# A two-layer decoder step on one core: a rebuilt first stage, a wider first step of the second layer, and the last norm's squares moved

### Which function is being tuned?

```python
def swiglu(h, w_gu, w_down):
    g, u = jnp.split(h @ w_gu, 2, axis=-1)
    return (jax.nn.silu(g) * u) @ w_down

def moe(h, w_router, w_gu, w_down):
    logits = (h @ w_router).astype(jnp.float32)
    top_v, top_i = lax.top_k(logits, TOP_K)
    top_w = jax.nn.softmax(top_v, axis=-1)
    gates = jnp.sum(jax.nn.one_hot(top_i, N_EXPERTS, dtype=jnp.float32) * top_w[..., None], axis=-2)
    gates = gates.astype(h.dtype)
    out = jnp.zeros_like(h)
    for e in range(N_EXPERTS):
        out = out + gates[:, e:e + 1] * swiglu(h, w_gu[e], w_down[e])
    return out

def mixer(xn, conv_buf, ret_state, pos, w_in, conv_w, w_conv_out, w_ret_out, w_o, log_gamma):
    b, T, _ = xn.shape
    z = xn @ w_in
    cuts = [D_CONV, 2 * D_CONV, 3 * D_CONV,
            3 * D_CONV + D_RET, 3 * D_CONV + 2 * D_RET, 3 * D_CONV + 3 * D_RET, 3 * D_CONV + 4 * D_RET,
            3 * D_CONV + 4 * D_RET + D_MODEL]
    cb, cc, ch, q, k, v, g, ga, gr = jnp.split(z, cuts, axis=-1)
    conv_out, new_buf = short_conv(cc * ch, conv_buf, conv_w)
    a = (cb * conv_out) @ w_conv_out
    q = rope(q.reshape(b, T, RET_HEADS, RET_DK).astype(jnp.float32), pos)
    k = rope(k.reshape(b, T, RET_HEADS, RET_DK).astype(jnp.float32), pos) * (RET_DK ** -0.5)
    v = v.reshape(b, T, RET_HEADS, RET_DV).astype(jnp.float32)
    o, new_state = retention(q, k, v, ret_state.astype(jnp.float32), log_gamma)
    mu = jnp.mean(o, axis=-1, keepdims=True)
    var = jnp.mean(jnp.square(o - mu), axis=-1, keepdims=True)
    o = ((o - mu) * lax.rsqrt(var + EPS)).reshape(b, T, RET_HEADS * RET_DV)
    r = (jax.nn.silu(g.astype(jnp.float32)) * o).astype(xn.dtype) @ w_ret_out
    m = jax.nn.sigmoid(ga) * a + jax.nn.sigmoid(gr) * r
    return m @ w_o, new_buf, new_state

def rms_norm(x, g):
    x32 = x.astype(jnp.float32)
    y = x32 * lax.rsqrt(jnp.mean(x32 * x32, axis=-1, keepdims=True) + EPS) * g.astype(jnp.float32)
    return y.astype(x.dtype)
...
    for i in range(DEPTH):
        mix, nb, ns = mixer(rms_norm(x, norm_mix_g[i]), conv_bufs[i], ret_states[i], pos,
                            w_in[i], conv_w[i], w_conv_out[i], w_ret_out[i], w_o[i], log_gamma)
        new_bufs.append(nb)
        new_states.append(ns)
        x = x + mix
        hn = rms_norm(x, norm_ffn_g[i])
        if i % 2 == 0:
            f = swiglu(hn, w_dense_gu[i // 2], w_dense_down[i // 2])
        else:
            f = moe(hn.reshape(b * T, D), w_router[i // 2], w_exp_gu[i // 2],
                    w_exp_down[i // 2]).reshape(b, T, D)
        x = x + f
        gate = jax.nn.sigmoid(rms_norm(x, norm_ple_g[i]) @ w_ple_gate[i])
        x = x + gate * (p[i] @ w_ple[i])
    return rms_norm(x, norm_final_g), jnp.stack(new_bufs), jnp.stack(new_states)
```

### What was edited?

Beginning: the prompt rows are loaded in two halves of 512 features, the first weight chunk is issued behind the arrival of the identity, and the second behind the second half. VectorE fills a tile with zeros, and TensorE runs six matmuls on it ahead of the first transpose. VectorE copies four tiles of `x` before its first split. ScalarE casts the first weight chunk after four tiles of `xh` instead of six, then squares all 8 tiles, and GpSimd only adds them; VectorE's squares and the second `stat` matmul are gone, and `stat` stands behind the high passes of the second chunk.

Border: the first two `w_in` chunks of layer 1 do k 0 to 5 of four tiles, then `stat`, then k 6 and 7 of the four; two more PSUM banks are used, and the rest of `w_in` is straight code on TensorE instead of a loop. One cast of ScalarE stands earlier in its queue, the squares of tiles 4 and 5 later.

End: ScalarE's scaled copy of a tile stands ahead of its square, and VectorE makes one addition of the last sum of squares that GpSimd did. In the expert layer `rows_of(0)` stands behind two casts of VectorE.

```diff
@@ -365,13 +365,14 @@
         sgate = sb("sgate", [128, 1])
         eps_done, pprod = sem("eps_done"), sem("pprod")
+        in_x2, warm_ready, sum_done = sem("in_x2"), sem("warm_ready"), sem("sum_done")
         sqr_done, xg_done = sem("sqr_done"), sem("xg_done")
-        SQR = {3: 0, 5: 8, 6: 16}
+        SQR = {0: 0, 3: 8, 5: 16, 6: 24}
         scrt = scr[:, :].rearrange("p (t c) -> p t c", c=T)
 
         def sq_tile(norm, j):
 
-            return (pgt if norm == 5 else scrt)[:, j, :]
+            return (pgt if norm in (0, 5) else scrt)[:, j, :]
 
         def xg_tile(j):
@@ -393,11 +394,12 @@
         PG0, IN1 = TB[0]["pg"], TB[1]["in"]
         IN_BANK.update({PG0 + 3 + i: 4 + i for i in range(4)})
-        IN_BANK.update({PG0 + 7: PG0 % RING, IN1: 4, IN1 + 1: 5})
+        IN_BANK.update({PG0 + 7: PG0 % RING, IN1: 4, IN1 + 1: 5, IN1 + 4: 6, IN1 + 5: 7})
         IN_BANK.update({TB[l]["o"] + i: 4 + i for l in range(DEPTH) for i in range(2)})
 
         FREE_AFTER = {PG0 + 3 + i: None for i in range(4)}
-        FREE_AFTER.update({PG0 + 7: PG0 + 1, IN1: PG0 + 4, IN1 + 1: PG0 + 5, IN1 + 2: PG0 + 2, IN1 + 3: PG0 + 3})
+        FREE_AFTER.update({PG0 + 7: PG0 + 1, IN1: PG0 + 4, IN1 + 1: PG0 + 5, IN1 + 2: PG0 + 2, IN1 + 3: PG0 + 3,
+                           IN1 + 4: PG0 + 6, IN1 + 5: PG0 + 7})
         FREE_AFTER.update({TB[l]["o"] + i: None for l in range(DEPTH) for i in range(2)})
@@ -483,7 +485,10 @@
             xs = A["x_sample"].rearrange("b t f -> (b t) f")
             sp.dma_start(xtok[0:NB, 2, :], xs).then_inc(in_x, 16)
-            sp.dma_start(xtok[:, 0:2, :], xp.rearrange("(i p) f -> p i f", p=128)).then_inc(in_x, 16)
+            sp.dma_start(xtok[:, 0:2, 0:512], xp.rearrange("(i p) f -> p i f", p=128)[:, :, 0:512]).then_inc(in_x, 16)
+            sp.dma_start(xtok[:, 0:2, 512:1024],
+                         xp.rearrange("(i p) f -> p i f", p=128)[:, :, 512:1024]).then_inc(in_x2, 16)
+            sp.wait_ge(in_id, 16)
 
             def rows(w, nk):
@@ -493,6 +498,8 @@
                 if l == 0:
                     for i in range(14):
+                        if i == 1:
+                            sp.wait_ge(in_x2, 16)
                         if 2 <= i < RAW:
                             sp.wait_ge(raw_landed[i - 2], 16)
@@ -566,12 +573,11 @@
             def squares(norm):
 
-                tiles = 5 if norm == 0 else KT
+                tiles = KT
                 for j in range(tiles):
                     pool.wait_ge(*x_at(norm, j))
                     if j == 0:
-                        if norm > 0:
-                            pool.wait_ge(stat_ready, turn_of(norm))
+                        pool.wait_ge(stat_ready, turn_of(norm))
                         link(pool.tensor_tensor(sacc[:, :], x[:, 0, :], x[:, 0, :], ALU.mult))
                     else:
@@ -584,10 +590,10 @@
             def sums(norm):
 
-                tiles = 7 if norm == 6 else KT
+                tiles = 6 if norm == 6 else KT
                 for j in range(1, tiles):
                     pool.wait_ge(sqr_done, SQR[norm] + j + 1)
-                    if j == 1:
+                    if j == 1 and norm > 0:
                         pool.wait_ge(stat_ready, turn_of(norm))
                     first = sq_tile(norm, 0) if j == 1 else sacc[:, :]
@@ -601,7 +607,7 @@
             pool.memset(ub[:, :, 0:2], 0.0).then_inc(pad_done, 1)
             pool.wait_ge(pad_done, 1)
-            squares(0)
+            sums(0)
             for i in range(2):
                 pool.dma_start(ptok[:, i, :].rearrange("p (l f) -> p l f", l=2), pp[TT * i:TT * i + TT]).then_inc(in_p, 16)
@@ -781,9 +787,10 @@
             def final_tile(j):
 
-                square(6, j)
+                act.wait_ge(*x_at(6, j))
                 nc.scalar.activation(xg_tile(j), x[:, j, :], ACT.Copy,
                                      scale=vec[:, GAIN[6] + j:GAIN[6] + j + 1]).then_inc(xg_done, 1)
+                square(6, j)
 
             if last:
@@ -802,16 +809,19 @@
                 if i > 0:
                     split_x(3, (2 * i - 2, 2 * i - 1))
-                if i == 3:
-                    cast(b["pg"] + i + AHEAD, turns)
-                if i > 0:
+                if 0 < i < 3:
                     square(3, 2 * i - 2)
                     square(3, 2 * i - 1)
+                if i == 2:
+                    cast(b["pg"] + 3 + AHEAD, turns)
                 sigmoid(2 * i)
+            square(3, 4)
+            square(3, 5)
             sigmoid(7)
             split_x(3, (6, 7))
             square(3, 6)
             square(3, 7)
+            cast(CB[1]["in"] + AHEAD)
@@ -1013,14 +1023,17 @@
             act.wait_ge(eps_done, 1)
             act.wait_ge(tile_taken, 1)
-            split_x(0, range(0, 6))
+            split_x(0, range(0, 4))
             cast(0)
-            split_x(0, range(6, 8))
+            split_x(0, range(4, 8))
             cast(1)
+            for j in range(KT):
+                square(0, j)
             for l in range(DEPTH):
                 b, t = CB[l], TB[l]
                 mixn = NORM_OF["in", l]
-                cast(b["in"] + AHEAD)
+                if l == 0:
+                    cast(b["in"] + AHEAD)
                 root(mixn)
                 for i in range(1, 14):
@@ -1219,6 +1232,9 @@
                 add(6)
                 add(7)
+                dve.wait_ge(sq_ready, 7)
+                dve.wait_ge(sqr_done, SQR[6] + 7)
+                v.tensor_tensor(nwt[:, :], sacc[:, :], sq_tile(6, 6), ALU.add).then_inc(sum_done, 1)
                 return
             for i in range(4):
@@ -1234,14 +1250,14 @@
                 if i == 3:
                     cast(b["pg"] + i + AHEAD, turns)
+            mine(7)
             add(6)
-            mine(7)
             add(7)
             split_x(24, 3, 6)
...
 
 
-        def moe_dve(dve, v, cast, recip, take, split_x, link, n_chain, newton, more_squares):
+        def moe_dve(dve, v, cast, recip, take, split_x, link, n_chain, newton):
             b = CB[1]["ffn"]
@@ -1476,9 +1492,9 @@
             cast(CB[1]["pw"] + AHEAD)
             rescale(0)
-            rows_of(0)
             cast(b + AHEAD)
             cast(b + 1 + AHEAD)
+            rows_of(0)
             n = dve.value_load(passes[0:1, 0:1], min_val=1, max_val=3)
             most = dve.value_load(passes[0:1, 1:2], min_val=NE - 2, max_val=ITEMS - 2)
@@ -1539,17 +1555,6 @@
                     v.scalar_tensor_tensor(y, ms, 1.5, y, ALU.add, ALU.mult).then_inc(last, 1)
 
-            def more_squares():
-
-                v.tensor_tensor(nwt[:, :], x[:, 5, :], x[:, 5, :], ALU.mult).then_inc(dve_chain, 1)
-                n_chain[0] += 1
-                for j in (6, 7):
-                    link(v.tensor_tensor(sq_root[:, :], x[:, j, :], x[:, j, :], ALU.mult))
-                    ins = v.tensor_tensor(nwt[:, :], nwt[:, :], sq_root[:, :], ALU.add)
-                    if j == 6:
-                        link(ins)
-                ins.then_inc(sq2_ready, 1)
-
             def recip(norm):
                 k = turn_of(norm)
@@ -1565,6 +1570,7 @@
 
 
+            v.memset(sq[:, :], 0.0).then_inc(warm_ready, 1)
             v.memset(epsb[:, :], EPS).then_inc(eps_done, 1)
             dve.wait_ge(tile_ready, 1)
@@ -1576,16 +1582,15 @@
                 dve.wait_ge(tile_ready, 2 + j)
                 v.tensor_copy(x[:, j, :], PS[:, (1 + j) % RING, 0:T]).then_inc(tile_taken, 1)
-                if j >= 2:
-                    first_split(j - 2)
-            first_split(6)
-            first_split(7)
+                if j > 3:
+                    first_split(j - 4)
+            for j in range(4, KT):
+                first_split(j)
             dve.wait_ge(tile_ready, 10)
             v.tensor_copy(vec[:, 56:80], PS[:, 9 % RING, 128:152]).then_inc(dve_chain, 1)
...
             v.tensor_copy(cst[:, :, :, :].rearrange("p l k c -> p (l k c)"), PS[:, 9 % RING, 0:128]).then_inc(tile_taken, 1)
             cast(0)
-            more_squares()
             cast(1)
@@ -1755,7 +1760,7 @@
                     ple_dve(dve, v, cast, recip, take, split_x, 0)
                 else:
-                    moe_dve(dve, v, cast, recip, take, split_x, link, n_chain, newton, more_squares)
+                    moe_dve(dve, v, cast, recip, take, split_x, link, n_chain, newton)
 
             dve.wait_ge(root_ready, 6)
@@ -2167,6 +2172,33 @@
                 some(1, (6, 7)).then_inc(tile_ready, 1)
 
+            def two_late(c, p, each, norm):
+
+                outs = [free(p + n) for n in range(4)]
+
+                def some(n, ks, begins=False):
+
+                    cc, h = c + n // 2, n % 2
+                    for k in ks:
+                        if n == 0:
+                            pe.wait_ge(each[0], each[1][k])
+                        at = k * 256 + h * 128
+                        ins = three(outs[n], whi[:, cc % CAST, at:at + 128], wlo[:, cc % CAST, at:at + 128],
```

(46 more changed lines are left out.)

### Where does the old version spend its time?

One profiled execution on the slowest core, in us unless ns is written; L12 is line 12 of the kernel. 1 busy time (PEld: TensorE's weight loads), 2 busy tenths in 40 slices (PEclk: granted clock), 3 DMA queues, 4 the chain that ended last, 5 costly groups with the idle time before them and its releaser, 6 DMA issues.

```text
span 1739.2 us, 27478 instructions
## 1 busy us (share of the span) xinstructions
PE 1709.8 (98%) x10405; PEld 1523.9 (88%) x10405; DVE 1406.3 (81%) x1291; ACT 1082.3 (62%) x913; POOL 188.2 (11%) x172
## 2 busy tenths in 40 slices
PE   8999999999989999999999999999999999999997
PEld 7999999999989999888888888888888888888887
DVE  6786766566686867798888988888888888889987
ACT  4345454434553455677777777777777777777766
POOL 2112310000221122430000000000000000000002
PEclk9999999999999999999999999999999999999998
DMA  9655555655565554599999999999999999999990
GB/s 303 224 183 167 168 178 162 198 184 150 192 187 177 182 175 160 162 360 389 375 388 387 357 387 370 360 393 371 368 385 362 378 387 353 383 380 387 348 325 26
DMA packets 281101, 494.35 MB, mean 284 GB/s; under 512 B 8424, under 2 KB 127416, under 8 KB 281028
## 3 DMA queue, kind: packets, MB, share of 16 engines
q1 hardware_dynamic: 274816, 473.03, 76.7%
q0 software_dynamic: 6000, 20.15, 4.3%
q10 hardware_dynamic: 212, 0.14, 0.0%
HBM read 481.58 MB, written 11.71 MB: 284 GB/s over the span
## 4 chain that ended last, share of the span: by engine, by line
PE 91%; DVE 6%; ACT 2%; issue 1%; DMA 0%; POOL 0%; DVEq 0%; SPq 0%; ACTq 0%; POOLq 0%
PE PS L1904 12%; PE PS L1908 12%; PE PS L1907 12%; PE PS L2125 11%; PE PS L2128 10%; PE PS L2129 10%; PE PS L1924 6%; PE PS L1927 6%; PE PS L1928 6%; DVE wlo L1523 2%; PE PS L1942 1%; ACT whi L983 1%; PE PS L2336 1%; DVE xl L1530 0%; PE PS L1893 0%
## 5 line engine op out<-in xcount | busy, mean ns | idle before, releaser
L1523 DVE TENSOR_TENSOR wlo<-raw,whi 128x2048 fp32r<-128x2048 f32 x450 | 1040.3, 2316 | 229.1 <-ACT whi L983 225.4
L983 ACT ACTIVATE whi<-raw 128x2048 fp32r<-128x2048 f32 x450 | 862.0, 1918 | 378.2 <-PE PS L2125 168.3
L1904 PE MATMUL PS<-whi,xh 128*128 128x512 f32 x896 | 354.2, 395 | 1.8 <-DVE wlo L1523 1.1
L1908 PE MATMUL PS<-whi,xl 128*128 128x512 f32 x896 | 349.6, 390 | 0.0
L1907 PE MATMUL PS<-wlo,xh 128*128 128x512 f32 x896 | 348.6, 389 | 0.0
L2125 PE MATMUL PS<-xh,whi 128*128 128x264 f32 x1168 | 335.1, 287 | 5.6 <-DVE xl L1530 5.1
L2128 PE MATMUL PS<-xl,whi 128*128 128x264 f32 x1168 | 331.6, 284 | 0.0
L2129 PE MATMUL PS<-xh,wlo 128*128 128x264 f32 x1168 | 331.5, 284 | 0.0
L2125 PEld LDWEIGHTS PS<-xh,whi 128*128 128x128 f32 x1168 | 220.8, 189 | 7.0 <-DVE xl L1530 5.8
L2128 PEld LDWEIGHTS PS<-xl,whi 128*128 128x128 f32 x1168 | 220.9, 189 | 0.3
L2129 PEld LDWEIGHTS PS<-xh,wlo 128*128 128x128 f32 x1168 | 219.7, 188 | 0.0
(11 more groups left out here) (317 smaller groups left out, 1691.5 us busy)
## 6 DMA issues: line engine op xcount, KB each, us to landing
raw<-in_w_exp_gu SPq DMA_DIRECT2D x224, 1024.0 KB, 7.5
raw<-in_w_exp_down SPq DMA_DIRECT2D x112, 1024.0 KB, 7.0
raw<-in_w_in SPq DMA_DIRECT2D x44, 1024.0 KB, 5.5
raw<-in_w_dense_gu SPq DMA_DIRECT2D x28, 1024.0 KB, 5.1
raw<-in_w_dense_down SPq DMA_DIRECT2D x16, 896.0 KB, 5.2
raw<-in_w_o SPq DMA_DIRECT2D x8, 1024.0 KB, 5.3
raw<-in_w_ple_gate SPq DMA_DIRECT2D x8, 1024.0 KB, 5.6
scr<-in_state_ret POOLq DMA_DIRECT2D x8, 512.0 KB, 4.7
```

The costliest lines, as they stand in the source:

```text
L983: nc.scalar.activation(whi[:, c % CAST, :], raw[:, c % RAW, :], ACT.Copy).then_inc(hi_done, 1)
L1523: v.tensor_tensor(wlo[:, c % CAST, :], raw[:, c % RAW, :], whi[:, c % CAST, :].bitcast(F32), ALU.subtract).then_inc(lo_done, 1)
L1904: ins = mm(PS[:, bank, :], gh[:, 128 * kk:128 * kk + 128], wh, start=kk == 0, stop=False)
L1908: ins = mm(PS[:, bank, :], gl[:, 128 * kk:128 * kk + 128], wh, start=False, stop=kk == 7)
```

### How fast was the old version?

| what | value |
|---|---|
| time, median of 3 runs | 1742.34 us |
| lowest and highest | 1738.81 and 1742.71 us |
| time of the profiled execution | 1740.96 us |
| its span in the trace | 1739.2 us |
| TensorE matmul busy | 1709.8 us (98%) |
| VectorE busy | 1406.3 us (81%) |
| ScalarE busy | 1082.3 us (62%) |
| GpSimd busy | 188.2 us (11%) |
| chain that ended last | PE 91%, DVE 6%, ACT 2% |

### What happened to the run time?

Run time stayed within half a per cent, down by 0.40%.

| kernel | median | lowest to highest | runs | ratio of the times, 95% interval |
|---|---|---|---|---|
| before | 1742.46 us | 1738.81 to 1745.41 us | 13 | |
| changed | 1735.20 us | 1733.24 to 1738.21 us | 13 | 0.9960 [0.9951, 0.9969] |

The account below looks back on a forecast made before the run. TensorE, busy for 98% of the span, was taken as the bound. Beginning 3.0 us net, border 4.9, end 0.5 and expert cast 0.6 sum to 9.0 us, so 1733.3 us; predicted 1733 us, range 1728 to 1739 us.

Parts of the forecast that it names:

- The border's term: Border of the layers: 4.9 us gained from TensorE's waits for split tiles and sum of squares, 1 us of waiting left.
- 1.2 us for the sum: Border: TensorE's further wait for the sum of squares, which GpSimd ends at 508.8 us, about 1.2 us more.
- 1 us that would be left: Border: waiting allowed to remain, as the sum now stands directly behind the first wait; 1 us.
- The first wait: Border: TensorE's 4.71 us wait for the last split tiles, with 36 more matmuls, some 4.4 us, put ahead of it.
- The beginning's term: Beginning: 4.8 us gained by earlier product, zero matmuls and dropped sum matmul, less 1.8 us: 3.0 us net.
- a first product 3.1 us sooner: Beginning: with the cast two splits earlier, shorter queues and quicker transposes, first product at about 13.3 us, not 16.40 us.
- a slow stretch shortened by 1.3 us: Beginning: zero matmuls take most of the slow stretch under the first product's matmuls, 1.3 us.
- 0.4 us for a dropped sum matmul: Beginning: leaving out one sum matmul gives 0.4 us.
- The give-back at the weight loads: Beginning: chunk 4 lands only at 34.4 us, slack 3.8 us, and first loads are delayed; 1.8 us taken off.
- The end's term: End: last copy no longer waits for the last square, 0.42 us, and transposes overlap the square; 0.5 us gained.
- The expert layer's term: Expert layer: the moved expert cast gains perhaps 0.6 us.

### Why the total was right and most of its terms were not

The forecast was 1733 us, 9 us less, with a range of 1728 to 1739 us; the changed kernel took 1735.2 us. The total holds, but by errors that cancel and by luck, and 1.5 us of the 7.3 us are not shown to be the change's.

**Main cause: the border of the layers.** The kernel with the border part alone took 1735.95 us against 1742.32 us, ratio 0.9968 [0.9956, 0.9980], while the kernel with the beginning part alone took 1740.10 us, ratio 0.9997 [0.9986, 1.0007]. By the medians the border is 6.4 of the 7.3 us. In the trace it is 6.4 us too (6.3 us with the border part alone, and 6.3 to 6.4 us in all five traced kernels with the new border), in two parts.

One part is idle time. TensorE waited 4.71 us for the last split tiles of `x` and 0.36 us for the sum of squares; the changed kernel waits 0.32 us for the sum and, as a new wait, 0.52 us for a free accumulator: 4.2 us less. It has 36 more matmuls to do meanwhile. The split tiles and the sum also come some 2.1 us sooner, by the operations of ScalarE and VectorE that were moved. Without that the sum would hold TensorE for as much longer, so by this estimate some 2 us of the gain rest on it; no run separates the two.

The other part is clock: behind the idle wait the granted clock was 0.51 from 505 to 512 us, and in the changed kernel it is 1.00. With the wait kept but filled by ten needless matmuls, the clock stayed at 1.00, and TensorE came out 1.4 us further ahead although its wait for the sum grew by 0.5 us; in the changed kernel some 2 us of the 6.4 us are left for the clock, by difference. The Trainium skill (TensorE: Matmul & The Clock Gate, Part 1) says that a gate sets the array's clock by how busy TensorE has recently been. The traces agree, 1.00 with the wait filled and 0.51 without.

Straight code in place of the loop shows no gain: inside the former loop, from the 86th to the 90th of VectorE's weight subtractions, the lead on before stays at 5.6 us.

**The border's term was too small.** The prediction put the gain at the border at 4.9 us: 4.71 us of waiting for the tiles and 1.2 us for the sum, less 1 us that would be left. The first wait was read rightly. The 1.2 us were not idle time: the trace has 0.36 us of waiting for the sum, and the rest was the few matmuls ahead of it at half clock. The step left out was that clock, 1.4 us with the rest of the border kept and some 2 us by difference, which is seen by asking for the granted clock of the 7 us behind a long idle stretch.

**The beginning's term failed.** The prediction put it at 3.0 us net, from a first product 3.1 us sooner, a slow stretch shortened by 1.3 us and 0.4 us for a dropped sum matmul, less 1.8 us given back at the weight loads; the pair of traces shows 0.8 us, and the trace of the part alone 1.2 us (2.2 us by the medians). The first product did come 2.8 us sooner, near the 3.1 us forecast. Then two steps failed. First, the zero matmuls were to remove the slow stretch under the first product. They did bring a full clock under the transposes, which ran faster (0.52 us a tile instead of 0.82 us), but TensorE then idled 1.99 us for the first weight chunk, whose load the change issues later and whose cast waited 1.46 us for it, and the clock was 0.50 from 12.9 to 19.7 us, under the very products that it was meant for: the first 16 matmuls took 3.66 us as before. With four needless matmuls in that gap, in the kernel that has the old squares too, the clock stayed full and they took 2.03 us; that kernel took 1731.37 us, the fastest of all, against 1734.30 us without the four, of which 1.4 us are the fill's by the traces. Second, the squares moved to ScalarE were taken as harmless. ScalarE does the eight in 2.6 us, but only behind its first two casts, and GpSimd's additions ended at 27.5 us, where TensorE waited 1.23 us for the sum. With the squares divided between GpSimd (five tiles) and VectorE (three) as before, that wait was gone and the second chunk's step ended 1.2 us sooner, in the trace; the times (1734.30 against 1735.20 us) do not tell the two apart.

Why GpSimd was so late shows in its own rows. It starts at 17.6 us, and of its six further additions the two that run beside VectorE's weight subtractions take 2.68 us each and end 0.6 us after the subtraction does, while the four that run when VectorE is idle take 0.75 us. Those subtractions take longer too, 2.84 and 2.46 instead of 2.28 us. At 0.75 us each those two additions would have ended the sum 3.9 us sooner, by this estimate at 23.7 us, ahead of the 26.3 us at which TensorE began to wait. The Trainium skill (GPSIMD Engine Reference, 1. Specifications) says that GpSimd shares its SBUF interfaces with VectorE and contends with VectorE's instructions that have two SBUF inputs, which those subtractions are. The trace fits that; no run here took the subtractions away from beside the additions.

**The give-back at the weight loads did not come.** The prediction put it at 1.8 us, for a load of chunk 4 that lands late. In the changed kernel the casts of chunks 3 and 4 run back to back from 28.7 us with no wait for a load, so chunk 4 had landed by 30.5 us, where before it landed at 34.4 us. GpSimd's own loads go with it: they are issued behind its sum, from 27.8 us on instead of 17.6 us. In all eight traces the two go together: with GpSimd's loads issued from 15 to 18 us on, chunk 4 landed between 33.1 and 34.4 us (five traces), and with them from 27 to 28 us on, it was cast by 31.9 us at the latest (three). That these loads delay the weights was not tried alone. Even where casts did wait for loads (5.85, 1.31 and 1.04 us from 28 to 40 us in the kernel with the old squares and the gap filled), TensorE idled nowhere from 21 to 60 us. So no trace shows a price for the late load.

**The end's term was too large.** The prediction gave 0.5 us to the last copy standing ahead of the last square. In the pair of traces the sum matmuls moved by 0.1 us, and 0.4 us were lost, because the clock fell 0.4 us ahead of the 12 small sum matmuls instead of 0.5 us behind their start and they took 2.55 instead of 2.06 us. That loss is not shown to be the change's: in a traced kernel with the new end and in one with the old end, both with the clock still full there, they took 1.45 and 1.40 us, and the new end was 0.2 us shorter.

**The expert layer's term had the wrong sign.** The prediction had 0.6 us gained by the casts moved ahead of the row numbers. The row numbers moved behind two casts of VectorE start the next steps later: TensorE's wait of 1.09 us for a low part became waits of 0.16 and 1.42 us, and 0.8 us were lost in the trace; with the old order put back alone they were not. All three traced kernels with the new order lose 0.8 us there, and none of the four others does. The times of both orders (1735.20 and 1735.95 us) do not differ beyond their scatter.

**What the traces hide.** Short stretches at half clock come in the retention stage of some executions, 1.5 us each. The changed kernel's profiled execution had two, before's none, and so the spans differ by 2.8 us only. Without the two the traces give 5.9 us to the change. The medians give 7.3 us, because before's median lies 1.5 us above its profiled execution; no trace shows whether the change has a part in that. What moves those stretches is open: they were absent in the profiled executions of before, of the border part alone, of the beginning part alone and of the kernel with the old squares and the fill ahead of the first product, and present in four others. Nothing here tells whether they depend on more than chance.

### What carries over to other kernels?

When a long idle stretch of TensorE goes, look at the granted clock of the microseconds behind it: here the clock was worth 1.4 us or more beside 4.7 us of waiting. Matmuls that only keep the clock up must reach to the first product itself; the six put ahead of the transposes sped up the transposes and did nothing for the first product, as 2 us of idleness lay between. When a sum is moved to another engine, look at what runs beside it there, and follow it to the instruction that waits for it. Compare two traces by landmarks (the n-th start of a repeated instruction) before their spans are compared.

### What was not expected of the hardware?

- The clock went to half for 6.8 us inside a gap of 1.99 us between the short transposes and the first product, and stayed full when the gap was filled. In the retention stage of the changed kernel it was at half for 3.4 us at 142.6 and at 623.9 us, and for neither in the profiled execution of before, whose code there is the same.
- The same GpSimd addition of 128 x 264 elements took 2.68 us beside a VectorE subtraction of 128 x 2048 elements and 0.74 to 0.75 us with VectorE idle, and the subtractions took 2.84 and 2.46 instead of 2.28 us. The kernel with the beginning part alone shows the same lengths.
- The beginning scatters by itself: two executions with the same work in the first 30 us stood 1.3 us apart at the first product (16.40 and 15.10 us) and 1.7 us apart at the 7th subtraction.
